# Earlier transposes of normalised rows, and roots on ScalarE, in a fused transformer layer

### What does this kernel compute?

```python
h   = rmsnorm(x) * g_pre_mix
[u_pool | q | k | v] = h @ w_in                 # 4 x 512 columns
y_pool = multiscale_pool(u_pool) @ w_br_pool
y_sb   = stick_breaking_attention(q, k, v) @ w_br_sb     # 8 heads of 64
[g_pool | g_sb] = sigmoid(h @ w_gate + b_gate)
m   = (g_pool * y_pool + g_sb * y_sb) @ w_out
x   = x + rmsnorm(m) * g_post_mix
h2  = rmsnorm(x) * g_pre_mlp
x   = x + rmsnorm(relu(h2 @ w_up)**2 @ w_down) * g_post_mlp      # 4096 hidden columns

def rmsnorm(x):          # of each row, before the gain
    return x * rsqrt(mean(x * x) + 1e-6)
```

### What does the change do?

T1 of span p+2 is no longer a block of four in front of O: one transpose follows each of the last four branch units. h and h2 of the tiles that had to share the two buffers get places in space whose data is used up (HXS, in the big tile ATB), so their norms don't wait for a transpose. The norms of h2 for spans 0 and 1 are all made at one place each, ahead of T2. For spans 2 and 3 the roots behind O, and for span 3 those behind DN, go from VectorE to ScalarE as Exp(-0.5 * Ln(v)), and sums and squares are interleaved with O. The attention slots of span 2's O and T2 go to other units, since these units now count nothing in the table of costs. The diff, cut:

```diff
@@ list of units
-            UNITS.append(("BP", _p, _dc - 1, 0))
-            UNITS.append(("BS", _p, _dc - 1, 0))
-    if _p + 2 < NP:
-        _add("T1", _p + 2, 4)
+            for _k, _kind in enumerate(("BP", "BS")):
+                UNITS.append((_kind, _p, _dc - 1, 0))
+                if _dc >= 7 and _p + 2 < NP:
+                    UNITS.append(("T1", _p + 2, 2 * (_dc - 7) + _k, 0))
@@ slots
+def cost(u):
+    return 0 if u[1] == 2 and u[0] in ("O", "T2") else COST.get(u[0], 8)
...
+        def h1(i):
+            return HBS[i % 4] if i % 4 < 2 else HXS[i - 2 if i < 8 else 4 + i % 4]
+        def h2(t):
+            return HBS[t] if t < 2 else HXS[t]
@@ order of squares
             for t in range(4):
                 order += [("o", 4 * p + t), ("p", 4 * p + t)]
-            order += [("x1", 4 * p + t) for t in range(4)]
+                if p >= 2 and t:
+                    order.append(("x1", 4 * p + t - 1))
+            order += [("x1", 4 * p + t) for t in (range(4) if p < 2 else (3,))]
@@ scalar
+            def root(key, out, i, ms, more, done):
+                e.wait_ge(sq, nsq[key])
+                v = st(ms, i)
+                if more is not None:
+                    v = st(AV, 0)
+                    chain(e.activation(v, st(ms, i), AF.Identity, bias=st(more, i)))
+                chain(e.activation(st(AV, 1), v, AF.Ln, bias=st(EPC, 0), scale=1.0 / 256))
+                e.activation(st(out, i), st(AV, 1), AF.Exp, scale=-0.5).then_inc(done, 1)
...
-                    if a == 1 and j == 3 and p >= 2:
-                        for t in range(4):
+                    if p >= 2 and a == 1:
+                        root(("p", 4 * p + j), RO, 4 * p + j, MSO, MSP, rso)
+                        for t in {0: (), 1: (0,), 2: (1,), 3: (2, 3)}[j]:
                             square_x1(p, t)
+                            root(("x1", 4 * p + t), RX, 4 * p + t, MSX, None, rsx)
...
                 elif kind == "DN" and j == 7:
                     square(("db", 4 * p + a), bank(u), st(MSB, 4 * p + a), JK[:, 0:512])
+                    if p == NP - 1:
+                        root(("db", 4 * p + a), RD, 4 * p + a, MSA, MSB, rsd)
@@ vector
             def norm_x1(p, t):
                 if t >= 2:
-                    e.wait_ge(dmm, DONE[("T2", p, t - 2, 0)])
+                    e.wait_ge(xa, 4 * p + t - 1)
+                if p >= 2:
+                    e.wait_ge(rsx, 4 * (p - 2) + t + 1)
...
-                        elif b[3] == 1:
-                            norm_x1(b[1], 0)
-                            norm_x1(b[1], 1)
+                        else:
+                            norm_x1(b[1], b[3] - 1)
+                            norm_x1(b[1], b[3])
...
-                    if b and a == 7 and p + 2 < NP:
-                        norm_x(4 * p + 8, 4)
-                        norm_x(4 * p + 9, 0)
+                    if p + 2 < NP and (a == 5 and b or a == 6 or a == 7 and not b):
+                        t = 2 * a + b - 11
+                        norm_x(4 * p + 8 + t, 0 if t else 4)
...
-                    if p >= 2 and a == 1 and j % 2:
-                        rstd_out(p, j - 1)
+                    if p >= 2 and a == 0 and j:
                         add_out(p, j - 1)
-                        add_out(p, j)
+                        if j > 1:
+                            norm_x1(p, j - 2)
                     if p >= 2 and a == 1 and j == 3:
-                        rstd_x1(p, 0)
-                        norm_x1(p, 0)
-                        norm_x1(p, 1)
-                        rstd_x1(p, 2)
-                elif kind == "T2" and a < 2:
-                    norm_x1(p, 2 + a)
+                        add_out(p, 3)
+                        norm_x1(p, 2)
+                        norm_x1(p, 3)
```

More of the change, by code:

```diff
@@ L173, in _slots @@
         w = [0.3 + (512 - STEPS[k]["c0"]) / 512 if k < NST else 0.5 for k in range(first, last)]
-        total, share = sum(COST.get(UNITS[u][0], 8) for u in range(a, b + 1)), sum(w)
+        total, share = sum(cost(UNITS[u]) for u in range(a, b + 1)), sum(w)
         done = got = 0.0
         for u in range(a, b + 1):
-            done += COST.get(UNITS[u][0], 8)
+            done += cost(UNITS[u])
             while n < last and (got + w[n - first]) / share <= done / total + 1e-9:
@@ L251, in build_nc @@
         UH = sb("UH", [128, 64], F32)
-        ST = sb("ST", [128, 192], F32)
+        ST = sb("ST", [128, 196], F32)
         PZ = [es.enter_context(nc.psum_tensor("pz%d" % i, [128, 512], F32)) for i in range(3)]
@@ L272, in build_nc @@
         HBS = [HB[:, 0:1024], HB[:, 1024:2048]]
+        HXS = [ATf[:, i * 1024:i * 1024 + 512].bitcast(BF16) for i in range(8)]
         HALF = [HBf[:, 0:512], HBf[:, 512:1024]]
@@ L302, in st @@
             return ST[:, base + i:base + i + n]
-        MS1, MSO, MSP, MSX, MSA, MSB, R1, RO, RX, RD, VA, VB, T16 = 0, 16, 32, 48, 64, 80, 96, 112, 128, 144, 160, 164, 168
+        MS1, MSO, MSP, MSX, MSA, MSB, R1, RO, RX, RD, VA, VB, T16, AV, EPC = 0, 16, 32, 48, 64, 80, 96, 112, 128, 144, 160, 164, 168, 184, 192
         def slot(m):
@@ L324, in build_nc @@
         dfa, dfb, fin = sem("down_a"), sem("down_b"), sem("final")
+        rso, rsx, rsd, ac, epc = sem("root_out"), sem("root_x1"), sem("root_down"), sem("act_chain"), sem("eps")
         qk_d, sg_d, rc_d, sc_d, su_d = sem("qk"), sem("sig"), sem("carry"), sem("scan"), sem("att")
@@ L392, in attend @@
                     hp, q, c, b0 = t["hp"], t["q"], t["c"], t["c0"] // 128
-                    e.wait_ge(ev_d, m + 1)
+                    if m + 1 >= NST:
+                        e.wait_ge(ev_d, m + 1)
                     if t["first"] and t["grp"]:
@@ L414, in tensor @@
                     e.wait_ge(hb1 if kind == "T1" else hb6, 4 * p + a + 1)
+                    src = h1(4 * p + a) if kind == "T1" else h2(a)
                     for k in range(8):
-                        i = e.transpose(bank(u).bitcast(BF16)[:, k * 128:(k + 1) * 128], HBS[a % 2][:, k * 128:(k + 1) * 128], IDN[:])
+                        i = e.transpose(bank(u).bitcast(BF16)[:, k * 128:(k + 1) * 128], src[:, k * 128:(k + 1) * 128], IDN[:])
                 elif kind in ("Q", "K", "U"):
@@ L467, in square, with chain @@
                 e.activation(junk, src, AF.Square, scale=0.5, accum_out=dst).then_inc(sq, 1)
+            nch = 0
+            def chain(i):
+                nonlocal nch
+                nch += 1
+                i.then_inc(ac, 1)
+                e.wait_ge(ac, nch)
+            def root(key, out, i, ms, more, done):
[6 more added lines that the diff above has]
+                e.activation(st(out, i), st(AV, 1), AF.Exp, scale=-0.5).then_inc(done, 1)
             def square_x(i):
@@ L494, in attend @@
                     e.activation(AS[m % 2][:, :, c0:512], PT3[:, :, c0:512], AF.Copy).then_inc(ev_d, 1)
+            e.wait_ge(epc, 1)
             square_x(0)
@@ L590, in norm_x @@
                     rstd(R1, i, stats, MS1)
-                if i % 4 >= 2 or i in (4, 5):
-                    e.wait_ge(dmm, DONE[("T1", (i - 2) // 4, (i - 2) % 4, 0)])
-                e.scalar_tensor_tensor(out=HBS[i % 2], in0=xs(i), scalar=st(R1, i), in1=G1, op0=ALU.mult, op1=ALU.mult).then_inc(hb1, 1)
+                if i % 4 >= 2:
+                    e.wait_ge(hb1, i - 1)
+                elif i == 4 or i == 5:
+                    e.wait_ge(dmm, DONE[("T1", 0, i - 4, 0)])
+                e.scalar_tensor_tensor(out=h1(i), in0=xs(i), scalar=st(R1, i), in1=G1, op0=ALU.mult, op1=ALU.mult).then_inc(hb1, 1)
             def norm_x1(p, t):
                 if t >= 2:
-                    e.wait_ge(dmm, DONE[("T2", p, t - 2, 0)])
-                e.scalar_tensor_tensor(out=HBS[t % 2], in0=x1(t), scalar=st(RX, 4 * p + t), in1=G3, op0=ALU.mult,
+                    e.wait_ge(xa, 4 * p + t - 1)
+                if p >= 2:
+                    e.wait_ge(rsx, 4 * (p - 2) + t + 1)
+                e.scalar_tensor_tensor(out=h2(t), in0=x1(t), scalar=st(RX, 4 * p + t), in1=G3, op0=ALU.mult,
                                        op1=ALU.mult).then_inc(hb6, 1)
@@ L606, in add_out @@
                 e.wait_ge(s_r[t], 16 * (p + 1))
+                if p >= 2:
+                    e.wait_ge(rso, 4 * (p - 2) + t + 1)
                 e.wait_ge(dv, VECS[("O", p, 1, t)])
@@ L661, in attend @@
                                              op0=ALU.mult, op1=ALU.max if t["diag"] else ALU.bypass).then_inc(sc_d, 1)
+            e.memset(st(EPC, 0), EPS).then_inc(epc, 1)
             e.wait_ge(s_gain[0], 16)
@@ L667, in vector @@
                 kind, p, a, j = u
-                if kind == "T1" and a < 2:
-                    norm_x(4 * p + 2 + a, 2 if p == 0 and a == 0 else 0)
+                if kind == "T1" and p == 0 and a < 2:
+                    norm_x(2 + a, 2 if a == 0 else 0)
                 if kind == "Q" and p == 0 and a == 3:
@@ L672, in vector @@
                     norm_x(5, 0)
+                if kind == "K" and p == 0 and a in (1, 2):
```

(8 more changed lines are left out.)

### What does the profiler show before the change?

The page is one execution under the profiler, slowest core; times in us unless marked ns, Lnnn a source line. Parts: engine busy times, 40 slices in busy tenths (PEclk is TensorE's granted clock), DMA queues, the critical chain, the costliest instruction groups (busy, mean ns, idle before and its releaser), DMA issues.

```text
span 1241.8 us, 20533 instructions; the slowest of 8 cores (1228.7 to 1241.8 us)
## 1 busy us (share of the span) xinstructions
PE 1045.0 (84%) x6352; PEld 482.8 (39%) x6352; DVE 691.2 (56%) x984; ACT 569.9 (46%) x1009; POOL 403.4 (32%) x431
## 2 busy tenths in 40 slices
PE   1898577887999888869699999895999988949995
PEld 1443223433444333334344444342444433424442
DVE  2436835685665466378666556567566563263304
ACT  3555343554555445446465544444555642233210
POOL 0133234122334456432233445551234452200003
PEclk9999688897999989989799998897999999979998
DMA  8823189545884927934366273472132314813431
GB/s 223 216 52 77 26 189 213 207 97 111 168 153 87 168 81 195 277 133 129 105 170 181 66 196 112 127 254 85 69 133 72 136 52 135 288 68 125 147 136 68
DMA packets 29866, 171.67 MB, mean 138 GB/s; under 512 B 4288, under 2 KB 4288, under 8 KB 16192
## 3 DMA queue, kind: packets, MB, share of 16 engines
q1 hardware_dynamic: 23184, 129.32, 30.3%
q0 software_dynamic: 6576, 41.03, 20.0%
HBM read 173.62 MB, written 37.75 MB: 170 GB/s over the span
## 4 chain that ended last, share of the span: by engine, by line
PE 60%; DVE 17%; DMA 9%; issue 9%; ACT 3%; POOL 1%; DVEq 1%; SPq 0%; POOLq 0%; ACTq 0%
PE pd L449 19%; PE pd L454 13%; PE pd L431 6%; PE pd L420 4%; PE pt L387 4%; PE pd L444 4%; DVE RR L659 4%; DMA WS<-w_down 3%; PE pd L439 3%; PE po L400 3%; PE pz L376 3%; DMA WS<-wbf 2%; DMA WS<-w_gb 2%; DMA ATB<-x 2%; DVE ATB L638 1%
## 5 line engine op out<-in xcount | busy, mean ns | idle before, releaser
L659 DVE TENSOR_TENSOR_SCAN RR<-pz,RR,MSK 128x512 f32<-128x512 f32 x192 | 235.6, 1269 | 110.1 <-ACT pz L487 107.6
L760 POOL TENSOR_TENSOR AA<-RR 128x1024 bf16<-128x1024 f32 (+3 forms) x160 | 267.4, 1671 | 8.1 <-DVE RR L659 2.4
L454 PE MATMUL pd<-WS,ATB 128*128 128x512 bf16 x1024 | 237.6, 385 | 9.9 <-DMA WS<-w_down 9.6
L449 PE MATMUL pd<-H,WS 128*128 128x512 bf16 x1024 | 236.5, 389 | 2.8 <-ACT H L517 2.5
L487 ACT ACTIVATE pz<-pz 128x512 f32<-128x512 f32 (+3 forms) x320 | 151.6, 514 | 136.2 <-PE pz L376 136.2
L718 DVE TENSOR_TENSOR ATB<-pd,HB 128x512 bf16<-128x512 f32 x128 | 88.2, 689 | 130.7 <-ACT HB L547 130.6
L431 PE MATMUL pd<-HT,WS 128*128 128x512 bf16 x512 | 127.4, 401 | 27.8 <-DMA WS<-w_gb 9.7
L449 PEld LDWEIGHTS pd<-H,WS 128*128 128x128 bf16 x1024 | 98.3, 99 | 123.7 <-issue 13.6
L494 ACT ACTIVATE AS<-pt 128x1024 bf16<-128x1024 bf16 (+3 forms) x160 | 144.1, 901 | 4.2 <-PE pt L387 4.2
L454 PEld LDWEIGHTS pd<-WS,ATB 128*128 128x128 bf16 x1024 | 95.9, 99 | 125.8 <-issue 17.2
L659 DVE TENSOR_TENSOR_SCAN RR<-pz,MSK 128x512 f32<-128x512 f32 (+3 forms) x128 | 98.2, 809 | 76.8 <-ACT pz L487 74.5
(11 more groups left out here) (85 smaller groups left out, 982.0 us busy)
## 6 DMA issues: line engine op xcount, KB each, us to landing
WS<-wbf SPq DMA_DIRECT2D x54, 1024.0 KB, 5.3
wbf<-WS SPq DMA_DIRECT2D x22, 1024.0 KB, 8.6
WS<-wbf SPq DMA_DIRECT2D x20, 768.0 KB, 6.4
WS<-w_up POOLq DMA_DIRECT2D x12, 1024.0 KB, 9.3
WS<-w_down POOLq DMA_DIRECT2D x12, 1024.0 KB, 11.0
WS<-w_gb POOLq DMA_DIRECT2D x12, 768.0 KB, 11.0
X<-x SPq DMA_DIRECT2D x16, 512.0 KB, 10.9
out<-X SPq DMA_DIRECT2D x16, 512.0 KB, 9.9
```

What stands on the lines that cost most here:

```text
L449: i = e.matmul(bank(u), wblk(u, 8 * (a % 4) + k), H2[:, k, :], start=k == 0, stop=k == 7)
L454: i = e.matmul(bank(u), AT[:, 8 * (j % 4) + f, a * 128:(a + 1) * 128], wblk(u, 4 * f, 512), start=j % 4 == 0 and f == 0, stop=j % 4 == 3 a ...
L659: e.tensor_tensor_scan(out=r[:, hd, c0 + 1:513], data0=PZ[(2 * n + hd) % 3][:, c0:512], data1=MSK[:, 0:512 - c0], initial=1.0 if t["diag"] ...
L760: e.tensor_tensor(out=AA[n % 3][:, :, c0:512], in0=r[:, :, c0:512], in1=r[:, :, c0 + 1:513], op=ALU.subtract).then_inc(su_d, 1)
```

### What were the times without the change?

| | |
|---|---|
| time, median of 3 runs | 1245.83 us (1243.27 to 1247.43) |
| profiled execution | 1243.33 us, span of its slowest core 1241.8 us |
| spans of the 8 cores | 1228.7 to 1241.8 us, granted clock 0.929 to 0.938 |
| busy share | PE 84%, DVE 56%, ACT 46%, POOL 32% |
| TensorE's idle time before transposes of h | 45.5 us at 14 places, longest 19.7 |
| TensorE's idle time before transposes of h2 | 41.6 us at 12 places, longest 10.6 |
| of these, before the four T1 of span 2, of span 3 | 8.7 us, 8.0 us |
| of these, before the four T2 of span 0, 1, 2, 3 | 7.0, 8.7, 13.2, 12.6 us |
| chain that ended last | PE 60%, DVE 17%, DMA 9%, issue 9%, ACT 3% |

### What was expected?

TensorE (84% busy) was taken to bound the kernel, with the gain in its idle time ahead of transposes. Terms of 13, 2, 17, 2 and 2 us sum to 36, less 6: 1245.8 - 30 = 1216 us, range 1205 to 1231.

### What happened to the run time?

The edit saved 1.4% of the run time.

The changed kernel took 1229.2 us (median of 4 executions, 1226.3 to 1273.9) against 1245.6 us for the kernel before. The ratio is 0.986, 95% interval 0.984 to 0.989, so 16 to 18 us faster. A second measure is steadier than the slowest core: the mean of the 8 cores' spans, averaged over the executions. It fell from 1237.8 us to 1219.7 us, by 18.1.

A forecast was written before the change was run, and what follows sets the result against it.

The forecast's parts named there:

- Transposes of h, spread: these waits should go, 13 us: Spans 2 and 3: waits of 8.7 and 8.0 us for VectorE should go, counted as 6 and 7 us.
- Transposes of h2 for spans 0 and 1: ScalarE may copy none before the pooling ends, 2 us: Norms ahead of the pooling push its end back 2.5 us and copies wait for it: 1 us gained per span.
- Transposes of h2 for spans 2 and 3: 17 us: Idle of 13.2 and 12.6 us ahead of these transposes, mostly VectorE's root chains, shrinks by 8 + 9 us.
- the last row 8 us: Spans 2 and 3: square, root, sum, square, root, norm and transpose still needed for the last row, about 8 us against 18.
- The final roots save 2 us and the start 2: Two small terms: 2 us saved by the final roots and 2 us at the start of the kernel.
- A table load or two beside span 2: ScalarE pays one or two table loads beside span 2, within the gain of 8 + 9 us.
- 6 us off for denser attention or late weights: Allowance of 6 us taken off the sum of 36 for waits that return as denser attention or late weights.

### Why was the prediction right in its direction and range, and took the gain for twice its size?

The forecast was 1216 us, 30 under the kernel before; measured were 1229.2 and 16 to 18. It lies inside the range of 1205 to 1231, near its edge.

**The main cause.** The kernel is faster because the stretch behind w_out in the last two spans, where no other work of TensorE is left to cover the norms, is shorter, and the end of the last span with it. With this part of the change alone (roots on ScalarE, sums, squares and norms interleaved with w_out, attention's steps moved away) the kernel took 1230.0 us, with the other part alone (spread transposes of h, places of their own, early norms of h2 in spans 0 and 1) 1242.7 us, with both 1227.7 and before 1245.4 us. The roots' engine decides it: with all of the change but the roots left on VectorE the kernel took 1249.5 us. From the first w_out matmul to the first w_up matmul span 2 went from 35.2 to 31.8 us and span 3 from 35.1 to 28.7, and the last stretch from 41.5 to 38.7.

**"Transposes of h, spread: these waits should go, 13 us."** This is the step that failed. It took TensorE's idle time for a fault of the order and of the two buffers, and the rows point to VectorE's queue. Between branch 6 and w_out in span 0, VectorE has one root for four tiles, four norms, four products and the scans of two attention steps: it is busy 14.9 of the 17 us from 205 to 222 in the changed kernel, and was busy 13.8 of them before. Spreading TensorE's four transposes doesn't shorten that queue. (No run took work off VectorE at this place.) It shows in VectorE's timeline of the changed kernel:

```profile
204.09 1.18 DVE L624 TENSOR_SCALAR ST<-ST 128x4 f32<-128x4 f32 x1
205.38 1.13 DVE L612 TENSOR_SCALAR ST<-ST 128x4 int32<-128x4 int32 x1
...
208.22 1.28 DVE L638 SCALAR_TENSOR_TENSOR HB<-ATB,ST,GN 128x1024 bf16<-128x1024 f32 x1
209.42 1.80 DVE L708 TENSOR_TENSOR_SCAN RR<-pz,MSK 128x384 f32<-128x384 f32 x2
211.13 0.67 DVE L744 TENSOR_TENSOR ATB<-pd,ATB 128x512 f32<-128x512 f32 x1
211.72 2.42 DVE L638 SCALAR_TENSOR_TENSOR HB<-ATB,ST,GN 128x1024 bf16<-128x1024 f32 x1
```

The norms stand in line with scans and products at 208.2 and 211.7, and TensorE's transposes at 209.7 and 214.3 wait for them. Of span 2's 8.7 us of waits 5.2 stayed in place and 2.2 turned into a wait for GpSimd's merge, whose cover the block of transposes had been. What the stage did gain was then given back between w_out and the end of the V projection, where VectorE has the sums, the early norms, the pooling and the scans: with this part of the change alone the stage with the transposes fell from 35.3 to 29.0 us for the two spans, and the stage behind it rose from 110.2 to 118.6. This part alone took 3.5 us off the mean of the cores, 2.3 of them before span 0's gates: outside the start it is worth about 1 us, not 13.

**"Transposes of h2 for spans 0 and 1: ScalarE may copy none before the pooling ends, 2 us."** Right in mechanism and near in size: from the end of V to UP the two spans took 30.3 us before and 29.2 after. The wait of 6.8 us only changed its name, from a norm to ScalarE's copy. Without the pooling's window sums it vanished (0.3 us) and the kernel took 1208.5 us. The pooling is not all that hides the gain of the spread transposes and early norms: without those sums they were worth only 3 us in the mean of the cores and 5 on the slowest. What takes the rest there was not isolated; TensorE's waits in the MLP of span 0 for w_down's load were 5.0 us with them and 2.6 without, on the profiled cores.

**"Transposes of h2 for spans 2 and 3: 17 us."** The mechanism was right, the size too large: 3.4 + 6.4 = 9.8 us. The forecast gave the last row 8 us from its last matmul to the first of the MLP; it takes 12.7, as against 17.9 for span 3 before. What was missed in both spans is ScalarE's queue. With the roots it has more to do for a tile than TensorE, which needs 3.5 us for a tile's sixteen matmuls of w_out (TensorE's timeline, then ScalarE's for one tile of span 3):

```profile
1074.42 10.75 PE L463 MATMUL pd<-WS,ATB 128*128 128x512 bf16 x49 [0.98 <-POOL ATB L825]
```

```profile
1087.08 1.06 ACT L486 ACTIVATE JK<-X 128x1024 bf16<-128x1024 f32 x1 [0.28 <-DVE X L657]
1088.04 0.19 ACT L486 ACTIVATION_READ_ACCUMULATOR JK<-X 128x1 f32 x1
1088.32 0.29 ACT L504 ACTIVATE ST<-ST 128x1 f32<-128x1 f32 x1
1088.70 0.20 ACT L505 ACTIVATE ST<-ST 128x1 f32<-128x1 f32 x1
1088.84 0.60 ACT L486 ACTIVATE JK<-pd 128x512 bf16<-128x512 f32 x1
...
1089.62 0.60 ACT L486 ACTIVATE JK<-pd 128x512 bf16<-128x512 f32 x1
...
1090.40 0.29 ACT L503 ACTIVATE ST<-ST 128x1 f32<-128x1 f32 x1
1090.79 0.29 ACT L504 ACTIVATE ST<-ST 128x1 f32<-128x1 f32 x1
1091.18 0.20 ACT L505 ACTIVATE ST<-ST 128x1 f32<-128x1 f32 x1
1091.67 1.06 ACT L486 ACTIVATE JK<-X 128x1024 bf16<-128x1024 f32 x1 [0.29 <-DVE X L657]
```

From one square of a sum (1087.08) to the next (1091.67) are 4.6 us, in which ScalarE stands 0.3 us for a sum: three squares, two roots, and the wait for the sum, which itself waits for the root just made. TensorE's matmuls of w_out run ahead of this, and the queue is worked off behind them. The chain that ended last goes to and fro there between ScalarE's square and root and VectorE's sum of 1.28 us. Still, ScalarE is the better engine for it: with the roots on VectorE a tile took up to 7.3 us and the kernel 1249.5 us. In span 2 the moved attention steps cost another 3.1 us, which the forecast had at nothing in this stage: with only these steps moved, the stretch from w_out to w_up took 38.3 us there in place of 35.2, and nearly as much was won elsewhere.

**"The final roots save 2 us and the start 2."** Measured 2.8 and 2.0.

**"A table load or two beside span 2"** was right: every core shows two there. A third one, in span 3, was not counted; it lies on the chain that ended last:

```profile
1077.47 0.30 ACT ST L503
1077.84 1.28 ACT L504
1079.13 0.30 ACT ST L504
```

**"6 us off for denser attention or late weights."** Denser attention cost nothing in the whole: with only the moved steps the kernel took 1244.5 us beside 1244.7. The allowance was taken for the wrong reason and was too small for the right one, the queue of VectorE in spans 0 and 1.

### What carries over to other kernels?

Idle time of an engine in front of an instruction tells who came last, not what would come next: before counting it as a gain, sum the work that the releasing engine has queued over the whole stretch, because reordering the waiting engine leaves that sum as it is. A gate deeper in the same stretch (here the pooling, whose space the copies overwrite) takes back what an earlier step won. And where small serial steps are moved to an idle engine, count that engine's whole period for a tile against the producer's: it was 4.6 us against 3.5, and of the 17 us forecast behind w_out the move brought 9.8.

### What did the runs show of the hardware?

VectorE's smallest instructions can last until GpSimd's instruction beside them ends. The root's first two steps over 128x4 elements took 1.18 and 1.13 us in the changed kernel, the following ones 0.16. GpSimd's timeline there:

```profile
203.36 1.89 POOL L812 TENSOR_TENSOR AA<-RR 128x1024 bf16<-128x1024 f32 x1
205.21 1.26 POOL L825 TENSOR_TENSOR ATB<-ATB 128x512 bf16<-128x512 f32 x1
```

Both of VectorE's steps began while one of these ran. The first ended at 205.27, GpSimd's at 205.25; the second at 206.51, GpSimd's at 206.47. So 2 us of the 4.1 us that this root took on the path to the first transpose were a wait for GpSimd. By the Trainium skill, page "SBUF — State Buffer", section "Who interferes with whom", VectorE and GpSimd share a pair of ports under an exclusive lock, and tensor_scalar is among the VectorE instructions that can want it. The trace agrees with it, with the ends above. Larger instructions show the same: a sum of the pooling over 128x521 elements that took 0.70 us alone took 2.20 us, from 278.31, beside GpSimd's 1.99 us from 277.98, and so VectorE's ten sums of a span took 9.7 and 10.3 us in place of 7.

A change of ScalarE's table cost 1.37 us from the end of one activation (839.61) to the start of the next (840.98), of which the load was 1.28. TensorE's group of eight 128x128 transposes took 1.01 us where the granted clock was 0.50 and 0.61 where it was 1.00. Per tile, a root of Ln and Exp on ScalarE took 0.6 us for one square and 1.0 us where two squares had first to be added, against 1.8 us for VectorE's chain.
